# Four PSUM banks for the paired down projections of two SwiGLU FFNs, and the last product tile ahead of their evictions

## The chip, the cores and the metric

The kernel runs on one core of a Trainium2 chip. The metric is device time in microseconds of one launch, the median of several runs. One further execution was recorded by the hardware profiler; its trace is what the rows below are read from.

## What is computed

One inference step of a decoder layer, for 1024 prompt tokens and 8 sample tokens at once (1032 columns of the activations, which are kept transposed). The layer is an FFN, a mixer of latent attention and dilated attention, and a second FFN, and a final norm. The part that matters here is the FFN, which occurs twice:

```
def swiglu(x, w_gate, w_up, w_down):
    return (jax.nn.silu(x @ w_gate) * (x @ w_up)) @ w_down

h = x + 0.5 * swiglu(rmsnorm(x, norm_ffn1), w_gate, w_up, w_down)      # FFN 1
...                                                                     # the mixer
h = h + 0.5 * swiglu(rmsnorm(h, norm_ffn2), w_gate, w_up, w_down)      # FFN 2
```

The model width is 1024 (8 chunks of 128), the hidden width 2816 (22 chunks of 128).

## The kernel before, in words

**Tiling.** The 1032 tokens are cut into three tiles of 352, 352 and 328 columns. Every product is made of three matmuls, because each operand is split into a high part and a rest (`w_hi`, `w_lo`, `u_hi`, `u_lo`, `h_hi`, `h_lo`): high by high, high by rest, rest by high (`mm3`, lines 801 to 805). Weights come as units of 128 x 1024 through two raw buffers; GpSimd splits each into the four-slot ring `w_hi`/`w_lo` (lines 706 and 709) as soon as TensorE has used a slot (`unit_used`).

**The FFN loop.** The 22 hidden chunks are worked in 11 pairs. The first pair's gate and up products are made by `first_gate_up`. Then, ten times, TensorE does two chunks of gate and up for the next pair (`gate_up`, 144 matmuls each) and the down projection of the pair before (`down`, 144 matmuls); the loop body of `ffn` holds two such rounds, its two halves. After the loop `last_down` does the eleventh pair. So each FFN has ten paired downs and one last down.

**Banks.** PSUM has eight banks. Gate tile t goes to bank t, up tile t to bank 3 + t, and the 24 output blocks of a down (8 chunks of the width by 3 tiles, six matmuls each) alternate between banks 6 and 7: block j goes to bank 6 + j % 2 and waits until block j - 2 has been added to `x` (`down_evac`, counted from 2).

**The other engines.** For each tile ScalarE takes silu of the gate (line 1547), VectorE multiplies it by the up tile (line 1950, `h_mul`), ScalarE rounds the product to `h_hi` (line 1551), and VectorE subtracts to get `h_lo` (line 1954). VectorE also evicts the down blocks: `x += 0.5 * block` (line 1959). Each engine follows its own list in order, and the lists meet at semaphores. VectorE's list around the start of a down is: product of the last tile of the pair's second chunk, eviction of block 0 (the `between` of `hidden`), `h_lo` of that tile, evictions of blocks 1 to 23.

The lines of the change: `gate_up` (821), `down_block` (860), `down` (870) and `last_down` (878) on TensorE; `hidden` (1942), `add_down_block` (1957), `add_down` (1962) and `ffn` (1966) on VectorE.

Of the kernel before, what the change touches and what calls it, by code (L numbers as in the profile page):

```python
# [29 lines left out]
P = 128  # L30
D = 1024
KD = D // P
# [4 lines left out]
TILES = [(0, 352), (352, 352), (704, 328)]  # L37
NT = len(TILES)
# [3 lines left out]
NPAIR = NF // 2  # L42
# [59 lines left out]
def build(nc, io):  # L102
    with ExitStack() as ctx:
# [43 lines left out]
        x = at(123872, "x", [P, KD, TOK])  # L147
        raw = at(156896, "raw", [P, RAW, UW])
        w_hi = at(165088, "w_hi", [P, RING, UW], F32R)
# [101 lines left out]
        ps = ctx.enter_context(nc.psum_tensor("ps", [P, 8, 512], F32))  # L251
# [30 lines left out]
        silu_done = sem("silu_done")  # L282
        h_mul = sem("h_mul")
# [3 lines left out]
        down_evac = sem("down_evac")  # L287
# [95 lines left out]
        def tile(t):  # L383
            return slice(TILES[t][0], TILES[t][0] + TILES[t][1])
# [37 lines left out]
        N_R = 2 * 6  # L422
        R_BASE = [0, N_R, N_R + 48]

        def ss_bank(q, t):
            return t if q == 3 else 6 + t % 2 if q != 1 else 4 + t

# [370 lines left out]
        def _(pe):  # L798
            mm = nc.tensor.matmul

            def mm3(out, wh, wl, xh, xl, start, stop):

                a = mm(out, wh, xh, start=start, stop=False)  # L803
                mm(out, wh, xl, start=False, stop=False)  # L804
                return a, mm(out, wl, xh, start=False, stop=stop)  # L805
# [12 lines left out]
                mm(ps[:, ss_bank(q, t), 0:TILES[t][1]], ones[:], acc_of[q][:, tile(t)], start=True, stop=True  # L818
                   ).then_inc(ss_ready, 1)

            def gate_up(f, c, n, s, released, normed=None):

                pe.wait_ge(split_done, n + 2)
                for t in range(NT):
                    for j, (bank, ready) in enumerate(((t, gate_ready), (3 + t, up_ready))):
                        pe.wait_ge(silu_done if j == 0 else h_mul, 3 * f + (t - 2))
                        for k in range(KD):
                            if normed is not None and j == 0:
                                pe.wait_ge(u_ready, NORMED[normed] + KD * t + k + 1)
                            a, b = mm3(ps[:, bank, 0:TILES[t][1]], w_hi[:, s + j, k * P:(k + 1) * P],  # L830
                                       w_lo[:, s + j, k * P:(k + 1) * P], u_hi[:, k, tile(t)], u_lo[:, k, tile(t)],
                                       k == 0, k == KD - 1)
                            if released and t == 0 and j == 0 and k == 0:
                                a.then_inc(unit_used, released)
                        b.then_inc(ready, 1)
# [21 lines left out]
                        if j == 0 and i in (0, 2, 4):  # L857
                            norm(q, i // 2)

            def down_block(p, par, s, j, m, t):  # L860
                pe.wait_ge(down_evac, 24 * p + (j + 1))
                for c in range(2):
                    a, b = mm3(ps[:, 6 + j % 2, 0:TILES[t][1]], w_hi[:, s + c, m * P:(m + 1) * P],
                               w_lo[:, s + c, m * P:(m + 1) * P], h_hi[:, par, c, tile(t)],
                               h_lo[:, par, c, tile(t)], c == 0, c == 1)
                    if j == 0 and c == 0:
                        a.then_inc(unit_used, 2)
                b.then_inc(down_ready, 1)

            def down(p, par, n, s):  # L870

                pe.wait_ge(split_done, n + 2)
                pe.wait_ge(h_ready, 6 * p + 6)
                for m in range(KD):
                    for t in range(NT):
                        down_block(p, par, s, NT * m + t, m, t)

            def last_down(p, n, q):

                pe.wait_ge(split_done, n + 2)  # L880
                pe.wait_ge(h_ready, 6 * p + 6)
                for t in range(NT):
                    for m in range(KD):
                        down_block(p, 0, 0, KD * t + m, m, t)
                        if q == 3 and (t, m) in ((1, 2), (2, 5)):
                            norm(q, t - 1)

            def ffn(w, n0, released):
                f0, p0 = w * NF, w * NPAIR
                first_gate_up(2 * w, n0, released)  # L890
                for i in range((NPAIR - 1) // 2):
                    for half in range(2):

                        s = 2 * half
                        n = 12 * i + (n0 + 4 + 6 * half)
                        gate_up(4 * i + (f0 + 2 + 2 * half), 0, n, s, 2, normed=2 * w if i + half == 0 else None)
                        gate_up(4 * i + (f0 + 3 + 2 * half), 1, n + 2, (s + 2) % 4, 2)
                        down(2 * i + (p0 + half), half, n + 4, s)
                last_down(p0 + NPAIR - 1, n0 + 3 * NF - 2, 2 * w + 1)
# [220 lines left out]
            for S in range(N_MLA):  # L1120
                if S < N_MLA - 1:
                    scores(S + 1)
                j, k, kbs = filler(S)
# [254 lines left out]
            for j in range(NT * EARLY):  # L1378
                m, t = divmod(j, NT)
# [19 lines left out]
            for m in range(KD):  # L1399
                n = U_MIX + m  # L1400
                s = n % RING
                pe.wait_ge(split_done, n + 1)
                for t in range(NT):
                    j = NT * m + t
                    bank = 2 * ((j + 2) % 3)
# [443 lines left out]
        def _(dve):  # L1849
# [37 lines left out]
            def last_norm(before):  # L1887
                q = 3
                for m in range(KD):
                    before(0, m)  # L1890
                quarter = TILES[0][1] // 4
                for m in range(KD):
                    before(1, m)
                    if m == 5:
                        dve.wait_ge(std_done, 3 * q + 1)
                    if m >= 5:
                        cols = slice((m - 5) * quarter, (m - 4) * quarter)
                        V.reciprocal(rstd[:, cols], rstd[:, cols])  # L1898
                for t in range(NT):
                    if t == 2:  # L1900
                        reciprocal(q, t)
                    for m in range(KD):
                        if t == 0:
                            before(2, m)
                        if t + m == 0:
                            cols = slice(3 * quarter, 4 * quarter)
                            V.reciprocal(rstd[:, cols], rstd[:, cols]).then_inc(r_done, 1)  # L1907
                        normalize(q, t, m)
                        if t == 0 and m == 7:
                            reciprocal(q, 1)  # L1910
# [28 lines left out]
                    if c == 1:  # L1939
                        normed(q, t)  # L1940

            def hidden(f, c, par, between=None):
                for t in range(NT):
                    b = (c + t) % 2
                    w = TILES[t][1]
                    dve.wait_ge(up_ready, 3 * f + (t + 1))
                    dve.wait_ge(silu_done, 3 * f + (t + 1))
                    if not (isinstance(f, int) and 3 * f + t < 2):
                        dve.wait_ge(h_ready, 3 * f + (t - 1))
                    V.tensor_tensor(h32[:, b, 0:w], ps[:, 3 + t, 0:w], silu[:, b, 0:w], ALU.mult).then_inc(h_mul, 1)  # L1950
                    if t == NT - 1 and between is not None:
                        between()
                    dve.wait_ge(h_hi_done, 3 * f + (t + 1))
                    V.tensor_tensor(h_lo[:, par, c, tile(t)], h32[:, b, 0:w], h_hi[:, par, c, tile(t)].bitcast(F32),  # L1954
                                    ALU.subtract).then_inc(h_ready, 1)

            def add_down_block(p, j, m, t):
                dve.wait_ge(down_ready, 24 * p + (j + 2))
                V.scalar_tensor_tensor(x[:, m, tile(t)], ps[:, 6 + j % 2, 0:TILES[t][1]], 0.5, x[:, m, tile(t)],  # L1959
                                       ALU.mult, ALU.add).then_inc(down_evac, 1)  # L1960

            def add_down(p):
                for j in range(1, NT * KD):
                    add_down_block(p, j, j // NT, j % NT)

            def ffn(w):
                f0, p0 = w * NF, w * NPAIR
                first_hidden(2 * w)
                with dve.Fori(0, (NPAIR - 1) // 2) as i:
                    for half in range(2):  # L1970
                        p = 2 * i + (p0 + half)
                        hidden(4 * i + (f0 + 2 + 2 * half), 0, 1 - half)
                        hidden(4 * i + (f0 + 3 + 2 * half), 1, 1 - half, lambda: add_down_block(p, 0, 0, 0))
                        add_down(p)

            dve.sem_inc(down_evac, 2)
# [6 lines left out]
            ffn(0)  # L1983
            for t in range(NT):
                for m in range(KD):
                    add_down_block(NPAIR - 1, KD * t + m, m, t)
                    if t == 1:
                        raw_lower(1, 0, (m,))
            raw_lower(1, 1, range(4))
# [403 lines left out]
            j = 4  # L2393
# [62 lines left out]
            for t in (1, 2):  # L2456
                add_square(dve, V, 2, t, KD - 1)
            ffn(1)
            last_norm(lambda t, m: add_down_block(2 * NPAIR - 1, KD * t + m, m, t))

# [170 lines left out]
```

## Time and profile before

| | us |
|---|---|
| median of 3 runs | 2587.69 |
| lowest and highest run | 2587.02, 2591.2 |
| span of the profiled execution | 2584.7 |
| its TensorE matmul busy time | 2481.7 (96%) |
| its VectorE busy time | 1113.6 (43%) |
| its GpSimd busy time | 881.2 (34%) |
| its ScalarE busy time | 575.7 (22%) |
| evictions of line 1959, all 528 of them | 271.0 |

A busy time is an average over stages with different limits, and a matmul's end is modelled, with the next matmul already running in it. So for TensorE the distance from start to start tells more than the share. PE stands for TensorE's matmuls, PEld for its weight loads, DVE for VectorE, ACT for ScalarE, POOL for GpSimd and SPq for the queue of SyncE, which issues the loads.

### The profile page before, as it was taken

The numbers are of one execution on the slowest core, as the hardware profiler recorded it, in microseconds if no ns is written. First come the engines' busy times: TensorE is split into PE (matmuls) and PEld (weight loads), VectorE is DVE, ScalarE is ACT, GpSimd is POOL, SyncE is SP. The second block draws the span as 40 slices with busy tenths as digits, with TensorE's granted clock in tenths as the row PEclk, the third lists the DMA queues.
The fourth block names the chain that finished last, engine by engine and source line by source line (L and its number), as shares of the span: only waits on it lengthen the run. The fifth ranks groups of instructions, "written<-read, shape, count | busy, mean of one in ns | idle before, by whom it ended". The sixth has DMA issues, their size and how long they took to land. (4 is left out here: it accounts for less than half of the span.)

```text
span 2584.7 us, 40647 instructions
## 1 busy us (share of the span) xinstructions
PE 2481.7 (96%) x16119; PEld 2355.6 (91%) x16119; DVE 1113.6 (43%) x1936; ACT 575.7 (22%) x1328; POOL 881.2 (34%) x451
## 2 busy tenths in 40 slices
PE   6999999999999999999999888899999999999996
PEld 6899999999999998999765567899899999999996
DVE  7523232323236864311566456655833223222226
ACT  6300000000014441211555335113400000000002
POOL 2334443334445542433000111344244333344333
PEclk9999999999999999999999899899999999999998
DMA  5122212122223332421211354552111211111111
GB/s 183 56 72 89 78 65 89 69 95 72 78 82 129 135 113 100 149 94 73 73 45 43 97 210 160 176 173 73 66 68 69 91 41 49 49 50 49 41 41 66
DMA packets 85311, 229.45 MB, mean 89 GB/s; under 512 B 8889, under 2 KB 47330, under 8 KB 84034
## 3 DMA queue, kind: packets, MB, share of 16 engines
q1 hardware_dynamic: 79066, 207.90, 23.2%
q10 hardware_dynamic: 6088, 19.23, 1.9%
q8 instruction: 127, 2.08, 0.3%
q14 instruction: 30, 0.25, 0.0%
HBM read 196.69 MB, written 74.39 MB: 105 GB/s over the span
## 5 line engine op out<-in xcount | busy, mean ns | idle before, releaser
L803 PE MATMUL ps<-u_hi,w_hi 128*128 128x352 f32 (+1 forms) x2880 | 930.3, 323 | 30.5 <-DVE w_lo L1858 12.4
L804 PE MATMUL ps<-u_lo,w_hi 128*128 128x352 f32 (+1 forms) x2880 | 922.2, 320 | 0.0
L805 PE MATMUL ps<-u_hi,w_lo 128*128 128x352 f32 (+1 forms) x2880 | 920.4, 320 | 0.0
L706 POOL TENSOR_TENSOR w_hi<-raw,zero 128x1024 fp32r<-128x1024 f32 x178 | 340.2, 1911 | 1295.3 <-PE ps L803 1119.7
L803 PEld LDWEIGHTS ps<-u_hi,w_hi 128*128 128x128 f32 x2880 | 543.5, 189 | 39.2 <-DVE w_lo L1858 12.7
L804 PEld LDWEIGHTS ps<-u_lo,w_hi 128*128 128x128 f32 x2880 | 544.0, 189 | 0.9
L805 PEld LDWEIGHTS ps<-u_hi,w_lo 128*128 128x128 f32 x2880 | 543.0, 189 | 0.0
L709 POOL TENSOR_TENSOR w_lo<-raw,w_hi 128x1024 fp32r<-128x1024 f32 x178 | 437.1, 2456 | 13.9
L1959 DVE SCALAR_TENSOR_TENSOR x<-ps,x 128x352 f32<-128x352 f32 (+1 forms) x528 | 271.0, 515 | 211.9 <-PE ps L805 211.8
L1950 DVE TENSOR_TENSOR h<-ps,silu 128x352 f32<-128x352 f32 (+1 forms) x120 | 62.0, 516 | 679.4 <-PE ps L805 679.1
L803 PE MATMUL ps<-h_hi,w_hi 128*128 128x352 f32 (+1 forms) x1056 | 341.4, 323 | 4.7 <-DVE x L1959 2.2
L804 PE MATMUL ps<-h_lo,w_hi 128*128 128x352 f32 (+1 forms) x1056 | 338.0, 320 | 0.0
L805 PE MATMUL ps<-h_hi,w_lo 128*128 128x352 f32 (+1 forms) x1056 | 337.7, 320 | 0.0
L1547 ACT ACTIVATE silu<-ps 128x352 f32<-128x352 f32 (+1 forms) x120 | 55.0, 459 | 725.1 <-PE ps L805 725.1
L803 PEld LDWEIGHTS ps<-h_hi,w_hi 128*128 128x128 f32 x1056 | 198.4, 188 | 13.4 <-DVE x L1959 12.9
L804 PEld LDWEIGHTS ps<-h_lo,w_hi 128*128 128x128 f32 x1056 | 198.8, 188 | 0.2
L805 PEld LDWEIGHTS ps<-h_hi,w_lo 128*128 128x128 f32 x1056 | 198.7, 188 | 0.0
L1551 ACT ACTIVATE h_hi<-h 128x352 fp32r<-128x352 f32 (+1 forms) x120 | 59.1, 492 | 449.4 <-DVE h L1950 449.4
L1954 DVE TENSOR_TENSOR h_lo<-h,h_hi 128x352 fp32r<-128x352 f32 (+1 forms) x120 | 91.7, 764 | 58.1 <-ACT h_hi L1551 58.1
L2099 DVE TENSOR_TENSOR stage<-ps,rstd 128x352 f32<-128x352 f32 (+1 forms) x48 | 24.5, 515 | 142.1 <-PE ps L805 138.4
L1592 ACT ACTIVATE swapped<-ps 32x352 f32<-32x352 f32 (+1 forms) x144 | 64.7, 449 | 79.9 <-PE ps L805 61.6
L1072 PE MATMUL ps<-kT,qT 128*128 128x512 f32 (+3 forms) x192 | 74.3, 497 | 2.5 <-ACT probs L1700 2.4
(289 smaller groups left out, 2669.3 us busy)
## 6 DMA issues: line engine op xcount, KB each, us to landing
raw<-in_wstream SPq DMA_DIRECT2D x186, 512.0 KB, 3.2
out_win_out<-in_cache_win SPq DMA_DIRECT2D x23, 1424.0 KB
latn<-in_cache_mla SPq DMA_DIRECT2D x128, 80.0 KB, 1.8
scratch_gates<-stage ACTq DMA_DIRECT2D x16, 516.0 KB, 2.6
out_win_out<-in_cache_win SPq DMA_DIRECT2D x7, 1168.0 KB
kv_d<-in_cache_win SPq DMA_DIRECT2D x24, 256.0 KB, 7.4
sgt<-scratch_gates SPq DMA_DIRECT2D x16, 352.0 KB, 3.6
scratch_x_mid<-x SPq DMA_DIRECT2D x1, 4128.0 KB, 22.4
```

Source lines behind the costliest of these rows:

```text
L706: nc.gpsimd.tensor_tensor(hi, raw[:, s % RAW], zero[:].to_broadcast([P, UW]), ALU.add).then_inc(w_hi_done, 1)
L709: nc.gpsimd.tensor_tensor(lo, raw[:, s % RAW], hi.bitcast(F32), ALU.subtract).then_inc(split_done, 1)
L803: a = mm(out, wh, xh, start=start, stop=False)
L804: mm(out, wh, xl, start=False, stop=False)
L805: return a, mm(out, wl, xh, start=False, stop=stop)
L1072: last = mm(ps[:, bank, 0:w], qT[i % 2][h][:, n * P:(n + 1) * P], kT[i % 2][h][:, a * P:a * P + w], start=True, stop=not diag)
L1547: A(silu[:, b, 0:w], ps[:, t, 0:w], ACT.Silu).then_inc(silu_done, 1)
L1551: A(h_hi[:, par, c, tile(t)], h32[:, b, 0:w], ACT.Copy).then_inc(h_hi_done, 1)
L1592: last = A(swapped[a:a + 32, e % 2, 0:w], ps[b:b + 32, bank, 0:w], ACT.Copy)
L1950: V.tensor_tensor(h32[:, b, 0:w], ps[:, 3 + t, 0:w], silu[:, b, 0:w], ALU.mult).then_inc(h_mul, 1)
L1954: V.tensor_tensor(h_lo[:, par, c, tile(t)], h32[:, b, 0:w], h_hi[:, par, c, tile(t)].bitcast(F32), ALU.subtract).then_inc(h_ready, 1)
L1959: V.scalar_tensor_tensor(x[:, m, tile(t)], ps[:, 6 + j % 2, 0:TILES[t][1]], 0.5, x[:, m, tile(t)], ALU.mult, ALU.add).then_inc(down_evac, 1)
```

## The change

The blocks of a paired down go round the four banks 0, 3, 6 and 7, so each waits for the eviction four blocks back. Banks 0 and 3 are those of the first gate and the first up tile: blocks 0 and 1 wait until the first tile of the pair's second chunk has been read from them, and the gate/up chunk after a down waits, in its first tile, for the evictions of the last blocks on banks 0 and 3 (blocks 20 and 21). On VectorE the eviction of block 0 moves behind `h_lo` of the last product tile. The last down of each FFN keeps banks 6 and 7 and its waits.

```diff
+        DOWN_BANK = [0, 3, 6, 7]
...
-            def gate_up(f, c, n, s, released, normed=None):
+            def gate_up(f, c, n, s, released, normed=None, after=None):
...
                         pe.wait_ge(silu_done if j == 0 else h_mul, 3 * f + (t - 2))
+                        if after is not None and t == 0:
+                            pe.wait_ge(down_evac, 24 * after + (23 + j))
...
-            def down_block(p, par, s, j, m, t):
-                pe.wait_ge(down_evac, 24 * p + (j + 1))
+            def down_block(p, par, s, j, m, t, bank):
                 for c in range(2):
-                    a, b = mm3(ps[:, 6 + j % 2, 0:TILES[t][1]], w_hi[:, s + c, m * P:(m + 1) * P],
+                    a, b = mm3(ps[:, bank, 0:TILES[t][1]], w_hi[:, s + c, m * P:(m + 1) * P],
...
                     for t in range(NT):
-                        down_block(p, par, s, NT * m + t, m, t)
+                        j = NT * m + t
+                        if j < 2:
+                            pe.wait_ge(silu_done if j == 0 else h_mul, 3 * (2 * p + 3) + 1)
+                        else:
+                            pe.wait_ge(down_evac, 24 * p + (j - 1))
+                        down_block(p, par, s, j, m, t, DOWN_BANK[j % 4])
...
-                        down_block(p, 0, 0, KD * t + m, m, t)
+                        j = KD * t + m
+                        pe.wait_ge(down_evac, 24 * p + (j + 1))
+                        down_block(p, 0, 0, j, m, t, 6 + j % 2)
...
-                        gate_up(4 * i + (f0 + 2 + 2 * half), 0, n, s, 2, normed=2 * w if i + half == 0 else None)
+                        gate_up(4 * i + (f0 + 2 + 2 * half), 0, n, s, 2, normed=2 * w if i + half == 0 else None,
+                                after=2 * i + (p0 + half - 1) if i + half > 0 else None)
...
-                    if t == NT - 1 and between is not None:
-                        between()
...
             def add_down(p):
-                for j in range(1, NT * KD):
-                    add_down_block(p, j, j // NT, j % NT)
+                for j in range(NT * KD):
+                    add_down_block(p, j, j // NT, j % NT, DOWN_BANK[j % 4])
...
-                        hidden(4 * i + (f0 + 3 + 2 * half), 1, 1 - half, lambda: add_down_block(p, 0, 0, 0))
+                        hidden(4 * i + (f0 + 3 + 2 * half), 1, 1 - half)
                         add_down(p)
```

## Rows read from the trace of the kernel before

Times are microseconds from the start of the span. "[x <-y]" behind a row of a timeline is the idle time of the engine before it and what ended that.

**Rows 1.** The first line of the profile's page.
```profile
span 2584.7 us, 40647 instructions
```

**Rows 2.** Windows of stages: start:end length, busy per engine (instructions), PEclk, DMA share, GB/s.
```profile
1060.00:1241.00 181.00, 180.42 (x1147) 180.42 (x1148) 28.79 (x51) 39.15 (x73) 66.81 (x32) 1.00 0.30 108
126.00:790.00 664.00, 662.51 (x4183) 657.75 (x4182) 210.10 (x382) 69.64 (x148) 264.40 (x131) 1.00 0.22 77
1900.00:2515.00 615.00, 613.72 (x3888) 611.30 (x3887) 178.31 (x324) 51.40 (x108) 232.91 (x108) 1.00 0.16 56
```

**Rows 3.** The same view: gate/up, down (second half), gate/up, down (first half).
```profile
149.24:194.50 45.26, 45.26 (x290) 45.26 (x289) 6.63 (x11) 5.24 (x11) 17.23 (x8) 1.00 0.22 80
194.50:217.72 23.22, 23.09 (x146) 22.82 (x145) 13.23 (x25) 0.48 (x1) 8.67 (x4) 1.00 0.29 109
217.72:262.99 45.27, 45.27 (x290) 45.27 (x289) 6.63 (x11) 5.23 (x11) 17.23 (x8) 1.00 0.23 79
262.99:286.03 23.04, 22.89 (x147) 22.62 (x146) 13.21 (x25) 0.48 (x1) 8.67 (x4) 1.00 0.14 46
```

**Rows 4.** Waits (us, times, longest): 126:765 (two rows), then 1899:2538, the paired loops.
```profile
PEld ps L803 <- DVE x L1959: 4.1, 10, 0.4
...
POOL w_hi L706 <- PE ps L803: 391.9, 28, 14.4
...
PEld ps L803 <- DVE x L1959: 4.2, 10, 0.5
```

**Rows 5.** Timeline of the second down, TensorE: start, length, engine, line, operation.
```profile
197.05 0.31 PE L804 MATMUL ps<-h_lo,w_hi 128*128 128x328 f32 x1
...
197.20 0.31 PE L805 MATMUL ps<-h_hi,w_lo 128*128 128x328 f32 x1
197.65 0.19 PEld L803 LDWEIGHTS ps<-h_hi,w_hi 128*128 128x128 f32 x1 [0.40 <-DVE x L1959]
...
197.92 0.32 PE L804 MATMUL ps<-h_lo,w_hi 128*128 128x352 f32 x1
...
198.08 0.33 PE L805 MATMUL ps<-h_hi,w_lo 128*128 128x352 f32 x1
...
198.57 0.19 PEld L803 LDWEIGHTS ps<-h_hi,w_hi 128*128 128x128 f32 x1
```

**Rows 6.** The same timeline, the other engines.
```profile
194.70 0.50 DVE L1950 TENSOR_TENSOR h<-ps,silu 128x328 f32<-128x328 f32 x1 [5.61 <-PE ps L805]
...
194.91 1.89 POOL L706 TENSOR_TENSOR w_hi<-raw,zero 128x1024 fp32r<-128x1024 f32 x1 [13.79 <-PE ps L803]
...
195.24 0.48 ACT L1551 ACTIVATE h_hi<-h 128x328 fp32r<-128x328 f32 x1 [3.70 <-DVE h L1950]
...
195.66 0.53 DVE L1959 SCALAR_TENSOR_TENSOR x<-ps,x 128x352 f32<-128x352 f32 x1 [0.46 <-PE ps L805]
...
196.11 1.05 DVE L1954 TENSOR_TENSOR h_lo<-h,h_hi 128x328 fp32r<-128x328 f32 x1
...
196.88 2.53 POOL L709 TENSOR_TENSOR w_lo<-raw,w_hi 128x1024 fp32r<-128x1024 f32 x1
...
197.08 0.97 DVE L1959 SCALAR_TENSOR_TENSOR x<-ps,x 128x352 f32<-128x352 f32 x2
```

**Rows 7.** Timeline of the last tile of a pair's first chunk.
```profile
240.76 1.90 POOL L706 TENSOR_TENSOR w_hi<-raw,zero 128x1024 fp32r<-128x1024 f32 x1 [13.93 <-PE ps L803]
...
241.60 1.41 DVE L1954 TENSOR_TENSOR h_lo<-h,h_hi 128x328 fp32r<-128x328 f32 x1 [0.55 <-ACT h_hi L1551]
```

**Rows 8.** Timeline at the end of the second down and the head of gate/up.
```profile
217.58 0.31 PE L805 MATMUL ps<-h_hi,w_lo 128*128 128x328 f32 x1
217.72 0.33 PE L803 MATMUL ps<-u_hi,w_hi 128*128 128x352 f32 x1
...
217.92 0.50 DVE L1959 SCALAR_TENSOR_TENSOR x<-ps,x 128x328 f32<-128x328 f32 x1 [0.38 <-PE ps L805]
```

**Rows 9.** Waits of SyncE's queue over the whole span (us, times, longest).
```profile
SPq L528 <- POOL w_lo L709: 1796.5, 166, 75.6
```

More of the change, by code:

```diff
@@ L1940, in first_hidden, with hidden @@
                         normed(q, t)
-            def hidden(f, c, par, between=None):
+            def hidden(f, c, par):
                 for t in range(NT):
@@ L1955, in hidden, with add_down_block @@
                                     ALU.subtract).then_inc(h_ready, 1)
-            def add_down_block(p, j, m, t):
+            def add_down_block(p, j, m, t, bank):
                 dve.wait_ge(down_ready, 24 * p + (j + 2))
-                V.scalar_tensor_tensor(x[:, m, tile(t)], ps[:, 6 + j % 2, 0:TILES[t][1]], 0.5, x[:, m, tile(t)],
+                V.scalar_tensor_tensor(x[:, m, tile(t)], ps[:, bank, 0:TILES[t][1]], 0.5, x[:, m, tile(t)],
                                        ALU.mult, ALU.add).then_inc(down_evac, 1)
             def add_down(p):
-                for j in range(1, NT * KD):
-                    add_down_block(p, j, j // NT, j % NT)
+                for j in range(NT * KD):
+                    add_down_block(p, j, j // NT, j % NT, DOWN_BANK[j % 4])
             def ffn(w):
@@ L1985, in _ @@
                 for m in range(KD):
-                    add_down_block(NPAIR - 1, KD * t + m, m, t)
+                    add_down_block(NPAIR - 1, KD * t + m, m, t, 6 + m % 2)
                     if t == 1:
@@ L2458, in _ @@
             ffn(1)
-            last_norm(lambda t, m: add_down_block(2 * NPAIR - 1, KD * t + m, m, t))
+            last_norm(lambda t, m: add_down_block(2 * NPAIR - 1, KD * t + m, m, t, 6 + m % 2))
 def order(g):
```

## The prediction, made before the changed kernel was built

> **What bounds the kernel now.** The profiled execution spans 2584.7 us [rows 1]; to see what fills it I read the windows first. In the two stretches that hold the pair loops of the two FFNs, TensorE is busy 662.5 of 664.0 us and 613.7 of 615.0 us at a granted clock of 1.00, its 2.4 GHz level, and VectorE for a third of the time at most [rows 2]. So TensorE's own stream sets the end there, and only a hole in that stream can give time back. The next view cuts one loop into its parts: two gate/up chunks with 288 matmuls take 45.26 or 45.27 us, a down projection with 144 matmuls takes 23.04 us in the first half of the loop body and 23.22 us in the second [rows 3]. All 20 pairs repeat these figures. At the rate of gate/up a down would take 45.26 / 2 = 22.63 us, so a down loses 0.41 us in the first half, and in the second 0.59 us, of which 0.18 is something else (below).
>
> The waits say whose hole it is: the weight loads of TensorE wait for the eviction in line 1959 ten times in each FFN's ten downs, 4.1 and 4.2 us together, 0.4 or 0.5 us at the longest; nothing else holds them in those stretches [rows 4]. The timeline of the second down shows the one place. Blocks 0, 1 and 2 run without a gap; the last matmul of block 2 starts at 197.20, the load of block 3 and with it its first matmul at 197.65, the next matmul at 197.92 [rows 5]. A 328-column matmul and a 352-column one, which take 0.15 us (197.05 to 197.20) and 0.16 us (197.92 to 198.08) from start to start, took 0.45 and 0.27 here: 0.72 - 0.31 = 0.41 us, the figure of the windows again.
>
> VectorE shows why block 3 waits [rows 6]. It multiplies the last product tile (194.70 to 195.20), then sits until block 0 is ready, evicts it (195.66 to 196.19), and only then makes h_lo, which ends at 197.16. Block 1 is evicted in the first half of the two evictions that start at 197.08, so at about 197.60, and the load of block 3, on the same bank, goes at 197.65. Two banks leave VectorE one block time (0.97 us) of delay, and the h_lo among the evictions is longer than that.
>
> **The change part by part.** *Four banks.* Block j now waits for the eviction of block j - 4 instead of j - 2, so block 3 no longer waits for block 1. Blocks 0 and 1 wait for the silu and the product of the first tile of the second chunk, done two tiles (some 14 us) earlier; blocks 2 and 3 wait for evictions 22 and 23 of the pair before, 45 us earlier. The hole at block 3 goes: 0.41 us per down, 10 downs in each FFN, 20 x 0.41 = 8.2 us. The last down of each FFN keeps its two banks and its order and gives nothing.
>
> *The last product tile first.* The first eviction moves behind h_lo. What is late next? h_hi ends at 195.72 [rows 6], so h_lo can start at about 195.76, 0.35 earlier than now. It gains nothing by that, because GpSimd is splitting weights: the h_lo at 241.60 starts 0.84 us after its GpSimd split of line 706 and takes 1.41 us, the one at 196.11 starts 1.20 after the split and takes 1.05; both end 2.25 us after the start of the split, some 0.35 after its end [rows 6, 7]. The moved h_lo stands to GpSimd as the one at 241.60 does (0.85 after 194.91), so I let it end at 197.16, where it ends today. Then block 0 is evicted by 197.60, block 1 by 198.05 and block 2 by 198.5, at the 0.97 us for two [rows 6]; block 3, finished 0.41 earlier than today, is evicted on time again. The new reader of bank 0 is block 4, whose first load is at 198.57 today [rows 5] and would be at 198.57 - 0.41 = 198.16. Eviction 0 sets it free at 197.65. It has 0.51 us to spare, block 5 has about 1.1. So the cover holds, and the cost of the move is zero; without the spare bank it would be a full 0.5 us per down.
>
> On the same row the Trainium skill speaks against the move: by "SBUF — State Buffer", section "Who interferes with whom", a VectorE instruction with two SBUF inputs and a GpSimd instruction that reads SBUF exclude each other for the whole instruction, and the order of issue decides who waits. By that rule h_lo could also wait for GpSimd's second operation; this is the second rival. The trace agrees with the first half of it, as both h_lo end shortly after the split does [rows 6, 7].
>
> *The next gate/up.* Its first gate tile now waits for eviction 20 and its first up tile for eviction 21. The last eviction of a down ends at 218.42, 0.84 us after the last matmul of its block starts [rows 8], and three blocks, 2.8 us, lie behind block 20, so eviction 20 is some 2 us old by then: no stall. These are 2 extra wait instructions in 18 chunks. At the present head of a chunk two waits are passed with 0.14 us between the starts of two matmuls, no more than inside a chunk [rows 8], so I take zero. As the other end I take the 0.11 us that a restart after a true wait costs (0.27 - 0.16, [rows 5]) for each of 36 waits: 4.0 us. Below zero an added wait can't go.
>
> *Weights and transfers.* GpSimd's splits hang on the first matmul of a down, which isn't moved; its split of line 706 waits 391.9 us for TensorE in the ten downs of the first FFN, so a stream that is 1.8% faster in a down leaves it ample [rows 4]. The loads and the window copies that SyncE issues are paced by these splits (1796.5 us of waiting for line 709 [rows 9]) and move with them; no DMA is added or moved.
>
> *What I can't place* is the 0.18 us by which the second half's downs are longer, spread over all their matmuls. The new banks may change it: plus or minus 10 x 0.18 = 1.8 us, taken as zero since gate/up runs on banks 0 to 5 at the common rate [rows 3].
>
> **The sum.** Against the profiled execution: 2584.7 - 8.2 = 2576.5 us of span [rows 1]. The median of the three runs, 2587.69, is 3.0 us above that span, and the chain between the FFNs is one stream, so I keep the difference: 2587.7 - 8.2 = 2579.5 us. The runs lie from 0.7 below to 3.5 above their median.
>
> **The rivals.** *Part of it is lost between the FFNs.* Were something there tied to a clock of its own (a queue of copies), the 4.1 us of the first FFN would turn into waiting: 2587.7 - 4.1 = 2583.6. For it: that part of the kernel has the waits for transfers. Against it: SyncE's issues follow the splits [rows 9]. *VectorE loses to GpSimd (slower).* If h_lo, asking earlier, had to wait for the second split as well (196.88 to 199.41, [rows 6]), it would end 0.35 later at 199.76, eviction 0 at 200.2, and block 4 would start its load at 200.25 in place of 198.16: 2.09 + 0.11 = 2.2 us lost where 0.41 was, 20 x 1.8 = 36 us, 2624. It decides from the point where h_lo ends 0.51 us later than today, and is worse than before from 0.92. Against it: the 20 h_lo of the first chunk's last tile have just this position and none was longer than 1.41. *The hole isn't the bank's.* If block 3 were held by something else at the same moment, the time stays at 2587.7; the load that goes 0.05 us after the eviction's end in every down speaks against it.
>
> TensorE's clock is none of these: the stretches with the holes and one of 181 us with hardly a hole all stand at 1.00 [rows 2]. By the Trainium skill's "TensorE: Matmul & The Clock Gate", section "A second HAM failure mode: psum-queue depth-cycling", short idle times between groups of matmuls can make the clock go up and down, and closing them would then give more than their length. The trace disagrees for holes of 0.41 us, so there is nothing to be had from that.
>
> **How the numbers follow.** Forecast (all 20 holes go): 0.82, with a range of its own from 2577.1 (1.8 of the odd downs and the runs' 0.7 below, rounded) to 2583.5 (the waits' 4.0). Part lost between the FFNs: 0.10. No change: 0.04. Slower by GpSimd: 0.04. The range from 2577 to 2583.7 takes in the first two and leaves out under 2 in 10. A difference of 0.2%, 5.2 us, is about what a measurement of this kernel can tell from none, so faster means under 2582.5: the forecast alone, 0.82; the two cases at 2583.6 and 2587.7 count as the same, 0.14; slower 0.04.
>
> **What would show it.** Both kinds of down 0.41 us shorter, 22.63 and 22.81; no weight load of a paired down waiting for the eviction; the h_lo of the last tile 1.41 us long and ending as now; three evictions in a row behind it; the gate/up chunks still 45.26. A hole at block 4 or at the head of gate/up, an h_lo over 2 us long, or downs of the old length would make the prediction wrong, each at its own step.

## The result, and the profile after

| | before | changed |
|---|---|---|
| median, us | 2587.44 (4 runs, 2587.02 to 2591.2) | 2577.48 (4 runs, 2575.84 to 2578.39) |
| span of the profiled execution, us | 2584.7 | 2574.8 |

The ratio is 0.9956, with a 95% interval of 0.9942 to 0.9970. Of the 2587.69 us on which the prediction was made that is 2576.3 us (2572.7 to 2579.9): faster by 0.4%, as forecast, by 11.4 us where 8.2 were foreseen, and 0.7 us below the lower end of the range. A second set of runs of the same changed kernel (below) gave 0.9952.

The same view as in [rows 3], of the changed kernel: gate/up, down of the second half, gate/up, down of the first half.

```profile
149.85:195.11 45.26, 45.26 (x290) 45.26 (x289) 6.63 (x11) 5.22 (x11) 17.22 (x8) 1.00 0.22 79
195.11:217.85 22.74, 22.74 (x146) 22.74 (x145) 13.52 (x25) 0.48 (x1) 8.69 (x4) 1.00 0.31 111
217.85:263.12 45.27, 45.27 (x291) 45.27 (x289) 6.63 (x11) 5.22 (x11) 17.21 (x8) 1.00 0.23 79
263.12:285.69 22.57, 22.57 (x146) 22.57 (x145) 13.53 (x25) 0.48 (x1) 8.67 (x4) 1.00 0.15 47
```

The chunks of gate and up take what they took; the downs went from 23.22 and 23.04 us to 22.74 and 22.57, and TensorE and its weight loads are busy through all of them. The forecast was 22.81 and 22.63. In the waits of the first FFN's paired loop no row of TensorE or its loads is left, where [rows 4] had ten; the longest are these (us, times, longest):

```profile
POOL w_hi L708 <- PE ps L805: 401.6, 29, 13.9
ACT silu L1560 <- PE ps L807: 350.2, 54, 25.7
DVE h L1963 <- PE ps L807: 327.2, 55, 7.3
ACT h_hi L1564 <- DVE h L1963: 213.4, 55, 4.1
DVE x L1970 <- PE ps L807: 86.5, 203, 0.5
```

All of them wait for TensorE or for what hangs on it. The timeline of the second down answers to [rows 5 to 7] (line 1965 is now h_lo, 1970 the eviction, 708 and 711 GpSimd's split):

```profile
195.11 0.32 PE L805 MATMUL ps<-h_hi,w_hi 128*128 128x352 f32 x1
195.31 0.50 DVE L1963 TENSOR_TENSOR h<-ps,silu 128x328 f32<-128x328 f32 x1 [5.60 <-PE ps L807]
...
195.52 1.89 POOL L708 TENSOR_TENSOR w_hi<-raw,zero 128x1024 fp32r<-128x1024 f32 x1 [13.80 <-PE ps L805]
...
195.85 0.48 ACT L1564 ACTIVATE h_hi<-h 128x328 fp32r<-128x328 f32 x1 [3.70 <-DVE h L1963]
...
196.36 1.41 DVE L1965 TENSOR_TENSOR h_lo<-h,h_hi 128x328 fp32r<-128x328 f32 x1 [0.55 <-ACT h_hi L1564]
...
197.49 2.55 POOL L711 TENSOR_TENSOR w_lo<-raw,w_hi 128x1024 fp32r<-128x1024 f32 x1
...
197.69 1.95 DVE L1970 SCALAR_TENSOR_TENSOR x<-ps,x 128x352 f32<-128x352 f32 x4
...
198.76 0.19 PEld L805 LDWEIGHTS ps<-h_hi,w_hi 128*128 128x128 f32 x1
...
198.92 0.32 PE L805 MATMUL ps<-h_hi,w_hi 128*128 128x352 f32 x1
```

h_lo takes 1.41 us and ends at 197.77, 2.25 after the start of the split, as it did before. Four evictions follow without a pause. The first ends at about 197.69 + 0.49 = 198.2, and the load of block 4, which needs its bank, goes at 198.76, half a microsecond later (0.51 foreseen).

### The profile page after: what moved, and what is told of

It is laid out like the page before. It is cut to its first block and busy times, and to the rows that moved or that the text cites. A ratio compares the mean times of both kernels' runs of the same rounds, so it can differ in the third digit from the quotient of the medians.

```text
span 2574.8 us, 40683 instructions
## 1 busy us (share of the span) xinstructions
PE 2475.5 (96%) x16119; PEld 2356.5 (92%) x16119; DVE 1119.9 (43%) x1936; ACT 575.2 (22%) x1328; POOL 881.4 (34%) x451
## 5 line engine op out<-in xcount | busy, mean ns | idle before, releaser
L1965 DVE TENSOR_TENSOR h_lo<-h,h_hi 128x352 fp32r<-128x352 f32 (+1 forms) x120 | 98.9, 824 | 69.0 <-ACT h_hi L1564 69.0
L1466 ACT ACTIVATE sq<-x 128x352 f32<-128x352 f32 (+1 forms) x96 | 45.2, 487 | 139.3 <-DVE x L1970 59.4
```

Source lines behind the costliest of these rows:

```text
L1466: A(sq[:, e % 4, 0:TILES[t][1]], x[:, m, tile(t)], ACT.Square).then_inc(sq_done, 1)
```

## The experiments

Theory A: a down loses 0.42 us because block 3 waits for eviction 1 behind an h_lo that GpSimd stretches, and a bank more covers that. Two things stayed to be explained: the downs gained a little more than that, and the whole gained more than the downs. For the first the table splits each paired down into its blocks 0 to 5, where the hole lies, and its blocks 6 to 23 (mean of ten downs, from the starts of their matmuls in each trace), and gives the sum of all 20:

```
                                  first half of the body     second half           20 downs
                                  0 to 5   6 to 23           0 to 5   6 to 23
before (3 traces)                 6.07-6.08 16.95 to 16.96    6.10     17.08-17.10  462.1 to 462.5
changed (4 traces)                5.65     16.92             5.68     17.06        453.1
four banks, old order             5.65     16.92             5.68     17.06        453.1
two banks, new order              6.97     16.96             6.99     17.09        480.1
two banks, later release          5.66     16.96             5.70     17.10        454.1
three banks, new order            6.08     16.92             6.10     17.06        461.6
three banks, old order            5.65     16.92             5.68     17.06        453.1
two banks, half evictions         5.90     16.92             5.91     17.06        458.0
two banks, added waits alone      6.08     16.96             6.09     17.10        462.3
```

**The banks or the order?** Four banks with VectorE's old order:

```diff
-                for j in range(NT * KD):
+                for j in range(1, NT * KD):
...
-                        hidden(4 * i + (f0 + 3 + 2 * half), 1, 1 - half)
+                        hidden(4 * i + (f0 + 3 + 2 * half), 1, 1 - half,
+                               lambda: add_down_block(p, 0, 0, 0, DOWN_BANK[0]))
```

> Four banks as in the change, but VectorE evicts block 0 ahead of the last h_lo, as before. Theory A (the hole at block 3 is the bank's, and four banks cover either order): no hole, downs of 22.57 and 22.74 us as in the changed kernel, 2577.5 us within 1.5. Rival B (the order of VectorE brings part of the gain): downs stay 0.1 to 0.4 us longer than that in each of 20 pairs, 2580 to 2585 us.

Measured: 2576.48 us, ratio 0.9953 (0.9940 to 0.9967), and downs as in the changed kernel to a hundredth. The order brings nothing; theory A.

Two banks with the new order, the other half of the change alone:

```diff
-                for j in range(1, NT * KD):
+                for j in range(NT * KD):
...
-                        hidden(4 * i + (f0 + 3 + 2 * half), 1, 1 - half, lambda: add_down_block(p, 0, 0, 0))
+                        hidden(4 * i + (f0 + 3 + 2 * half), 1, 1 - half)
```

> Two banks as before, but h_lo ahead of all evictions, as in the change. Theory A: eviction 0 ends at about 197.60 instead of 196.19 (times of the second down), block 2 wants bank 6 at 196.29 and starts about 1.36 + 0.11 us late, block 3 then finds its bank free; a down takes about 24.1 us, 1.06 more than before, 20 x 1.06 = 21 us: 2608 us. Rival B (the new order alone removes the hole, since h_lo ends no later than before): 2578 us. Rival C (the moved h_lo loses to GpSimd's second operation once evictions wait on it): over 2620 us.

Measured: 2605.94 us, 1.0068 (1.0055 to 1.0082), slower by 17.6 us; a down takes 24.08 or 23.92 us. The timeline of the second down:

```profile
198.13 1.41 DVE L1954 TENSOR_TENSOR h_lo<-h,h_hi 128x328 fp32r<-128x328 f32 x1 [0.55 <-ACT h_hi L1551]
...
199.47 0.94 DVE L1959 SCALAR_TENSOR_TENSOR x<-ps,x 128x352 f32<-128x352 f32 x2
200.03 0.19 PEld L803 LDWEIGHTS ps<-h_hi,w_hi 128*128 128x128 f32 x1 [1.34 <-DVE x L1959]
200.03 0.42 PE L803 MATMUL ps<-h_hi,w_hi 128*128 128x328 f32 x1 [1.04 <-DVE x L1959]
```

Here block 2 waits 1.34 us for the first eviction. So the new order has a price of its own, 0.9 us in each down, and the banks pay it.

**Is it GpSimd that stretches h_lo?** The kernel before, with the two weight slots set free later, so that the split doesn't meet h_lo:

```diff
-                if j == 0 and c == 0:
+                if j == 4 and c == 0:
                     a.then_inc(unit_used, 2)
```

> The kernel before, two banks and old order, but the down frees the two weight slots at its block 4 instead of block 0, so that GpSimd's split starts some 4 us later and doesn't meet h_lo. Theory A (the hole is h_lo stretched by GpSimd, 1.05 us instead of 0.53): h_lo ends at 196.64, eviction 1 at 197.16, the load of block 3, wanted at 197.20, is late by 0.03 at most; 20 x 0.4 = 8 us less, 2579 us. If two banks also cost pace (0.05 us per down, theory D: the remaining 1.1 us of the change's 9.3 in the downs), the blocks behind the hole keep their 0.9655 us for 352 columns where the changed kernel has 0.961, and downs take 22.63 and 22.80, not 22.57 and 22.74. Rival B (two banks are short whatever h_lo takes): hole of 0.41 stays, 2587 us.

The timeline of its second down:

```profile
195.53 0.53 DVE L1959 SCALAR_TENSOR_TENSOR x<-ps,x 128x352 f32<-128x352 f32 x1 [0.46 <-PE ps L805]
195.98 0.49 DVE L1954 TENSOR_TENSOR h_lo<-h,h_hi 128x328 fp32r<-128x328 f32 x1
196.51 0.53 DVE L1959 SCALAR_TENSOR_TENSOR x<-ps,x 128x352 f32<-128x352 f32 x1
...
198.59 1.89 POOL L706 TENSOR_TENSOR w_hi<-raw,zero 128x1024 fp32r<-128x1024 f32 x1 [17.61 <-PE ps L803]
```

h_lo takes 0.49 us, and the hole is gone with two banks and the old order: blocks 0 to 5 take 5.66 us. That is theory A's cause shown: 462.1 - 454.1 = 8 us less in the downs. The time fell to 2582.54 us (0.9976, 0.9967 to 0.9985) instead of the expected 2579, since the edit also moves the release in the last down. These are the waits of TensorE from there into the projection:

```profile
PE ps L803 <- DVE x L1959: 1.9, 2, 1.4
PE ps L803 <- DVE w_lo L1858: 1.8, 1, 1.8
```

So 3.7 us are given back: GpSimd's split now meets VectorE's u_lo work at the head of the second tile of that down (one u_lo takes 2.25 us there, where the longest of that tile takes 1.02 in the kernel before), and the projection's weights come late. From the start of that down to the same matmul of the projection, 260 matmuls on, this kernel takes 47.6 us and the kernel before 43.7.

**How many banks, and what of the pace?** Three banks with the new order (6, 7 and 5; the up tile on bank 5 waits for eviction 23):

```diff
-        DOWN_BANK = [0, 3, 6, 7]
+        DOWN_BANK = [6, 7, 5]
...
-                        if after is not None and t == 0:
-                            pe.wait_ge(down_evac, 24 * after + (23 + j))
+                        if after is not None and t == 2 and j == 1:
+                            pe.wait_ge(down_evac, 24 * after + 26)
...
-                        if j < 2:
-                            pe.wait_ge(silu_done if j == 0 else h_mul, 3 * (2 * p + 3) + 1)
+                        if j == 2:
+                            pe.wait_ge(h_mul, 3 * (2 * p + 3) + 3)
                         else:
-                            pe.wait_ge(down_evac, 24 * p + (j - 1))
-                        down_block(p, par, s, j, m, t, DOWN_BANK[j % 4])
+                            pe.wait_ge(down_evac, 24 * p + j)
+                        down_block(p, par, s, j, m, t, DOWN_BANK[j % 3])
...
-                    add_down_block(p, j, j // NT, j % NT, DOWN_BANK[j % 4])
+                    add_down_block(p, j, j // NT, j % NT, DOWN_BANK[j % 3])
```

> Three banks (6, 7 and 5) with the new order: block j waits for eviction j - 3. Theory A: eviction 0 frees its bank at 197.65, block 3 wants it at 197.20, a hole of about 0.41 to 0.45 us at block 3 again, and blocks behind it with a bank to spare; downs of about 23.0 us, 2586 to 2588 us. If pace is a matter of the spare bank (theory D), the 352-column blocks behind the hole take 0.961 us, the downs 22.99 and 23.16, 2586 us; if it isn't, 0.9655 us and 2587 us. Rival B (a third bank is enough): no hole, 2578 us.

Measured: 2585.21 us, 0.9990 (0.9981 to 0.9999). The hole is at block 3 again, now for eviction 0, with ten waits of the loads in the first FFN:

```profile
PEld ps L805 <- DVE x L1970: 4.1, 10, 0.4
```

but blocks 6 to 23 have the changed kernel's 16.92 us. So the pace behind the hole goes with a spare bank and not with the hole. With the old order (this edit and that of four banks with the old order together) three banks lose neither:

> Three banks (6, 7 and 5) with the old order of VectorE (block 0 ahead of the last h_lo). Theory A: block 3 waits for eviction 0, done at 196.19, block 4 for eviction 1, done at 197.60 and wanted at 198.16: no hole with one bank more, downs of 22.57 and 22.75 us, 2577 us, as the changed kernel. Rival B (the fourth bank is needed): a hole at block 4, over 2580 us.

Measured: 2574.73 us, 0.9948 (0.9931 to 0.9964), downs as in the changed kernel. A third bank is enough when block 0 is evicted ahead of h_lo.

To tell the moment of release from the pattern of banks, the kernel before with shorter evictions; it adds only the first 176 columns of each block to `x` and leaves out the rest (`a` is the tile's first column):

```diff
-            def add_down_block(p, j, m, t):
+            def add_down_block(p, j, m, t, w=None):
+                a, w = TILES[t][0], w or TILES[t][1]
...
-                V.scalar_tensor_tensor(x[:, m, tile(t)], ps[:, 6 + j % 2, 0:TILES[t][1]], 0.5, x[:, m, tile(t)],
+                V.scalar_tensor_tensor(x[:, m, a:a + w], ps[:, 6 + j % 2, 0:w], 0.5, x[:, m, a:a + w],
...
-                    add_down_block(p, j, j // NT, j % NT)
+                    add_down_block(p, j, j // NT, j % NT, 176)
...
-                        hidden(4 * i + (f0 + 3 + 2 * half), 1, 1 - half, lambda: add_down_block(p, 0, 0, 0))
+                        hidden(4 * i + (f0 + 3 + 2 * half), 1, 1 - half, lambda: add_down_block(p, 0, 0, 0, 176))
```

> The kernel before, but each eviction of a paired down adds only the first 176 columns of its block to x (the rest of the down's product is left out). Banks, order and waits are as before; evictions take about 0.34 us instead of 0.53, so a bank is free some 0.18 us earlier. Both theories: the hole at block 3 shrinks from 0.41 to about 0.23. Theory D1 (two banks cost pace because the eviction two blocks back ends at just the moment at which the next load is wanted): the blocks behind the hole go at the pace of three and four banks, 0.957 us for the first tile's blocks in the first half, and a down takes 22.80 us; 2583 us. Theory D2 (the pace hangs on the pattern of the banks, not on the time of release): those blocks keep 0.963 us, the down takes 22.86; 2584 us.

Measured: 2585.08 us, 0.9991 (0.9981 to 1.0000). The whole time is hardly told from the kernel before, but the downs are, at 458.0 us: blocks 6 to 23 take 16.92 and 17.06 us, with two banks, and the hole shrinks to 0.25 us. Its timeline has evictions of 0.34 us:

```profile
195.88 0.34 DVE L1960 SCALAR_TENSOR_TENSOR x<-ps,x 128x176 f32<-128x176 f32 x1 [0.46 <-PE ps L805]
196.14 1.24 DVE L1954 TENSOR_TENSOR h_lo<-h,h_hi 128x328 fp32r<-128x328 f32 x1
197.29 0.81 DVE L1960 SCALAR_TENSOR_TENSOR x<-ps,x 128x176 f32<-128x176 f32 x2
```

So it is the moment of release: with two banks a full eviction ends just when the next load is wanted, and each block is late by a few nanoseconds, 0.02 to 0.04 us over 18 blocks. That pace term is too small for a row of the waits.

**The last down too.** The change, with the last down of the first FFN on the four banks as well:

```diff
-                        pe.wait_ge(down_evac, 24 * p + (j + 1))
-                        down_block(p, 0, 0, j, m, t, 6 + j % 2)
+                        pe.wait_ge(down_evac, 24 * p + (j - 1 if q == 1 else j + 1))
+                        down_block(p, 0, 0, j, m, t, DOWN_BANK[j % 4] if q == 1 else 6 + j % 2)
...
                     def free(t, c=c):
+                        if c < 2 and t == 0:
+                            pe.wait_ge(down_evac, 24 * (NPAIR - 1) + 23 + c)
...
-                    add_down_block(NPAIR - 1, KD * t + m, m, t, 6 + m % 2)
+                    add_down_block(NPAIR - 1, KD * t + m, m, t, DOWN_BANK[m % 4])
```

> The change, and the last down of the first FFN goes round the four banks as well (the first two chunks of the projection then wait for its last evictions on banks 0 and 3). In the changed kernel that down still has holes at each block of its second tile, about 2.0 us in all, as VectorE also makes u_lo there. Theory A (two banks leave one block of delay): the holes go, about 1.8 us less than the changed kernel, 2575.5 us. Rival B (VectorE is the limit there, not the banks): holes move to the third tile or to the projection's head, 2577 us.

Measured: 2576.19 us, 0.9958 (0.9942 to 0.9975), no better than the changed kernel. That down shrinks from 24.77 us in the changed kernel to 22.97, but the projection behind it stops, in a matmul that waits for weights VectorE splits between its other work:

```profile
761.14:784.11 22.97, 22.97 (x147) 22.71 (x145) 17.67 (x32) 15.83 (x35) 20.73 (x16) 1.00 0.14 47
```
```profile
793.98 0.43 PE L805 MATMUL ps<-u_hi,w_hi 128*128 128x352 f32 x1 [1.43 <-DVE w_lo L1873]
```

What the banks give is taken back there: neither theory had that place right, though B's reading, that VectorE is the limit, holds.

**The rest of the gain.** The changed kernel once more:

> The changed kernel once more, beside the others of this call. Downs of 22.57 and 22.74 us again in all 20 pairs, so 9.3 us less in the downs; what the whole time shows beyond or short of 9.3 us is the stretch between the FFNs, which lay between 1155.7 and 1161.5 us in the traces so far without a change made to it.

Measured: 2574.99 us, 0.9952 (0.9935 to 0.9969), and 453.1 us in the downs again: 12.8 us of time, of which the downs make 9. Where the rest lies is told by cutting the span at the first and the tenth paired down of each FFN. Means of three traces of the kernel before (two of them below) and four of the changed one, in us:

```
                                        before     changed   difference
start to the first paired down          126.46     127.20      +0.74
first FFN, nine pairs                   615.29     611.23      -4.06
its tenth paired down                    23.17      22.74      -0.43
from there to the second FFN's first   1135.33    1131.95      -3.38
second FFN, nine pairs                  615.27     611.23      -4.04
its tenth paired down to the end         69.87      69.36      -0.51
span                                   2585.39    2573.71     -11.68
```

3.4 us come from a stretch that the change doesn't touch. It isn't one trace's luck alone: the five timings of kernels without the hole (the changed kernel twice, four banks and three banks with the old order, and the last down on four banks too) lie 10.0 to 13.0 us under the kernel before, each more than the 9.0 to 9.3 of the downs. These executions were meant for the stretch:

> The kernel before once more, for the stretch between the FFNs (from the start of the tenth paired down of the first to the first of the second), 1157.8 us in its first trace. Theory E (this stretch varies from execution to execution, whatever the downs do): it lies anywhere from 1153 to 1162 us. Theory F (the downs' banks also shorten this stretch): in the kernel before it stays at 1157 or above, as in the four traces with a hole in the downs so far (1157.8, 1160.2, 1157.0, 1160.5).

> A second look of the same kind at the kernel before. Theory E: anywhere from 1153 to 1162 us. Theory F: 1157 us or above.

> The changed kernel, the same stretch; 1155.7 and 1153.1 us in two traces so far, and 1161.3 and 1157.3 in two variants with the same downs. Theory E: anywhere from 1153 to 1162 us. Theory F: some 2 us below the kernel before on the whole, 1153 to 1157.

> A second look of the same kind at the changed kernel. Theory E: anywhere from 1153 to 1162 us. Theory F: 1153 to 1157 us.

> The kernel before with nothing but the 36 waits that the change adds at the heads of gate/up; each is met long before. By the prediction they cost nothing (4.0 us at most): downs and chunks as before, 615.2 to 615.4 us from the first paired down of an FFN to the tenth. For the stretch between the FFNs: theory E (it varies from execution to execution): anywhere from 1130 to 1138 us without the tenth down; theory G (it belongs to a build, and TensorE's longer program shifts it): 1130 to 1133 as in the four traces of the changed kernel; theory H (it comes from the downs' banks or order): 1134.6 to 1135.9 as in the three traces of the kernel before.

> A second look at the same kernel, with the same expectations; by theory G or H it lies within 1.5 us of the first look, by theory E it need not.

> The four banks with the old order once more: the stretch between the FFNs was 1138.5 us without the tenth down in its first trace, the longest of all, with the same downs as the changed kernel. Theory E: anywhere from 1130 to 1138. Theory G: 1137 to 1140 again, as it is the same build. Theory H (four banks shorten it): 1130 to 1134.

> A second look at the same kernel, with the same expectations.

The added waits alone are these lines of the change in the kernel before:

```diff
+                        if after is not None and t == 0:
+                            pe.wait_ge(down_evac, 24 * after + (23 + j))
```

Measured, the stretch without the tenth down (the first four expectations count it in with its 22.7 to 23.2 us):

```
before                     1134.65   1135.44   1135.90
added waits alone          1133.73   1135.19
changed                    1132.97   1132.10   1132.42   1130.32
four banks, old order      1138.54   1132.99   1130.28
```

One kernel, four banks with the old order, gave 1138.5, 1133.0 and 1130.3 (the first on another chip than the other two). So the stretch varies by 8 us with nothing changed in the kernel, which bears out E and ends theory G as it was put (the length belongs to a build). The traces part in the stretch's later half: from the first norm of the projection to the first work on the latent pages they agree within 0.6 us (648.8 to 649.4), but for the two kernels that change the last down, and spread from there.

Two places can be told apart there. The first is the 1506 matmuls from that work on, 155.5 to 161.8 us in the 18 traces. The time goes with TensorE's granted clock: 17.1 us at the 1.2 GHz level in the two traces of 155.5 us, 20.5 in eight of 156.4 to 158.3, 23.9 in five of 158.5 to 158.8, and 27.3 to 30.7 in three of 160.7 to 161.8. These are the shortest and the longest, two executions of four banks with the old order (the mean granted clock is the number after the brackets):

```profile
1439.51:1594.99 155.48, 136.96 (x1506) 106.67 (x1507) 86.48 (x175) 68.44 (x243) 22.48 (x15) 0.95 0.42 149
```
```profile
1437.76:1599.57 161.81, 142.95 (x1506) 112.63 (x1507) 84.96 (x174) 68.01 (x240) 22.53 (x15) 0.91 0.41 143
```

Whether the lower clock makes this place longer or longer waits let the clock fall isn't shown. It hardly parts the kernel before from the changed one: 157.3 and 157.1 us on the average.

The second place is the next 200 matmuls, in which TensorE waits for VectorE's `m_part`. They take 38.8 to 39.6 us in all six traces of kernels without the added waits (the kernel before, two banks with the new order, the later release, half evictions), 36.3 to 36.8 in ten of the twelve traces with them, and 38.1 and 39.3 in the other two. That is 2.3 of the 3.4 us. The wait in the kernel before, and in four banks with the old order:

```profile
1632.32 0.42 PE L803 MATMUL ps<-om_hi,w_hi 128*128 128x328 f32 x1 [3.15 <-DVE m_part L2363]
```
```profile
1626.87 0.42 PE L805 MATMUL ps<-om_hi,w_hi 128*128 128x328 f32 x1 [1.89 <-DVE m_part L2377]
```

The added waits alone, with two banks and the hole, are in the short group (36.4 and 36.8), so at this place neither spare banks nor the closed hole (theories F and H) are needed for the gain. It goes with the waits in TensorE's program, but two traces in twelve don't follow, and what path leads from there to `m_part` isn't shown: the cause of the 3.4 us stays open. In the loops the waits cost nothing, as these two show, of the kernel before and with the waits added:

```profile
126.20:741.62 615.42, 614.14 (x3891) 611.71 (x3889) 178.69 (x324) 51.41 (x108) 233.11 (x108) 1.00 0.22 78
```
```profile
127.78:743.06 615.28, 614.01 (x3891) 611.58 (x3889) 178.59 (x324) 51.39 (x108) 233.03 (x108) 1.00 0.22 78
```

## Why the prediction was right or wrong, point by point

*The hole and its owner:* right. Blocks 0 to 5 lose 0.42 us with two banks (0.41 foreseen), in all 20 downs, and it goes with a bank more or with an h_lo that doesn't meet the split. 20 x 0.42 = 8.4 us.

*The move of h_lo:* right, but for one price. It is stretched to 1.41 us, ends 2.25 us after the split's start, and block 4 finds its bank some 0.5 us before it is wanted. It ends 0.36 us after GpSimd's first operation does (197.77 against 195.52 + 1.89), less than the 0.49 us that it takes alone, so it wasn't held for the whole of that operation, as the rule behind the second rival would have it. That the cover is needed is shown by two banks with the new order; the working gave the lost cover "a full 0.5 us per down", and it measured 0.9. The second rival, h_lo behind GpSimd's second operation, occurred in no down.

*The next gate/up and the added waits:* right at zero in the loops; the bound of 4.0 us was needlessly wide.

*The pace behind the hole:* missed. I took the rate of gate/up as the best that a down can do, so that the first half's downs had only the hole to lose, and they fell below it, 22.57 against 22.63. The term of the sum was 20 x 0.41 = 8.2; what the downs gave, with the pace, is 462.1 to 462.5 less 453.1, 9.0 to 9.3 us. The 0.18 us that I couldn't place is still there (22.74 against 22.57), with any number of banks, and its cause stays open; of its 1.8 us nothing came. With the downs' 9.0 to 9.3 us alone the time would have been 2578.4 to 2578.7, within the range.

*The sum:* this is the step that put the range wrong: "the chain between the FFNs is one stream, so I keep the difference". That stretch isn't one stream. It varies by 8 us in one kernel, and in the traces of the changed kernel it was 3.4 us shorter than in those of the kernel before, 2.3 of them at the wait for `m_part`; why stays open. I had let three runs of the kernel before, 0.7 us below their median, stand for its spread; 9.0 + 3.4 - 0.7 at the start is the 11.7 us of the spans. The first rival had this place right and the sign wrong. (The lower end was also added up slightly wrong: 2579.5 - 1.8 - 0.7 is 2577.0 and not 2577.1, which changes nothing.)

## What to carry to other kernels

Two buffers between a producer and a consumer leave one block of delay; count what the consumer has to do besides in that time, with its contended length. Here one bank more hid it, while a reordering that looks freer cost 0.9 us in each down without it. Where the spare bank is not to be had, moving the other engine's work out of the way does the same, but only in the places where that work has nowhere worse to land. And ahead of setting a range in fractions of a percent, look at the stages that the edit does not touch: a few traces of one kernel, cut into stages, show which of them wander.

## What was not expected

A wait that never shows in the waits can still cost: two banks whose eviction ends just when the load wants them make 18 blocks 0.037 us longer (16.957 against 16.920, two of these kernels), and an eviction some 0.19 us shorter takes that away without another bank. The holes of the downs didn't touch the granted clock: it is 1.00, the 2.4 GHz level, in downs with none and in those where TensorE stands still for over a microsecond, as this window of the two banks with the new order shows:

```profile
196.89:220.97 24.08, 23.04 (x147) 22.74 (x145) 13.61 (x25) 0.48 (x1) 8.67 (x4) 1.00 0.30 105
```
